# Four stages of a hybrid encoder block: where VectorE and ScalarE work, norms, operand types and order of work

### What is the reference?

```python
def stick_breaking_attention(q, k, v):
    ...
        z = jnp.einsum("bhqd,bhkd->bhqk", q[:, :, q0:q1], kb).astype(jnp.float32) * scale
        ...
        mask = s_pos < t_pos
        log_keep = jnp.where(mask, jax.nn.log_sigmoid(-z), 0.0)
        after = lax.cumsum(log_keep, axis=3, reverse=True) - log_keep
        a = jnp.where(mask, jnp.exp(jax.nn.log_sigmoid(z) + after), 0.0)
        outs.append(jnp.einsum("bhqk,bhkd->bhqd", a.astype(vb.dtype), vb))
    ...

def hybrid_mixer(h, w_in, w_conv, g_conv_out, g_sb_out, w_out):
    ...
    y_conv = rms_norm(short_gated_conv(u, gate_b, gate_c, w_conv), g_conv_out)
    ...
    y_sb = rms_norm(o, g_sb_out.reshape(SB_HEADS, SB_HEAD_DIM)).reshape(bsz, S, SB_WIDTH)
    return jnp.concatenate([y_conv, y_sb], axis=-1) @ w_out

def memory_cross_attention(h, m, w_xq, w_xkv, w_xo):
    ...
    s = jnp.einsum("bqhd,bkhd->bhqk", q, k).astype(jnp.float32) * (XA_HEAD_DIM ** -0.5)
    p = jax.nn.softmax(s, axis=-1).astype(v.dtype)
    o = jnp.einsum("bhqk,bkhd->bqhd", p, v).reshape(bsz, S, XA_WIDTH)
    return o @ w_xo

def moe_ffn(h, w_router, b_router, w_gate_up, b_gate_up, w_down, b_down):
    ...
    def expert_block(args):
        xe, e = args
        gu = xe @ w_gate_up[e] + b_gate_up[e]
        g = jnp.minimum(gu[:, 0::2], SWIGLU_LIMIT)
        up = jnp.clip(gu[:, 1::2], -SWIGLU_LIMIT, SWIGLU_LIMIT)
        glu = g * jax.nn.sigmoid(g * SWIGLU_ALPHA)
        return ((up + 1.0) * glu) @ w_down[e] + b_down[e]
    ...

def reference(...):
        ...
        x = x + hybrid_mixer(rms_norm(x, g_mix[l]), ...)
        x = x + memory_cross_attention(rms_norm(x, g_xattn[l]), rms_norm(mem, g_mem[l]), ...)
        x = x + moe_ffn(rms_norm(x, g_ffn[l]), ...)
    return rms_norm(x, g_final)
```

### Which lines change?

The convolution's norm is made inside the projections: squares on ScalarE, sums over channels by two matmuls with a constant matrix, a root, a reciprocal, and the gain in place. The mixer norms then handle the 8 attention heads alone, and form the inverse root on ScalarE as exp(-0.5 ln). In stick-breaking attention VectorE caps the scores, read from PSUM, at 41 ahead of the exponential, where it capped the exponential at 2^60; the logarithm follows the exponential at once; every fourth high part is made by VectorE. In cross attention the scores and the weighted sum of values use f32r parts instead of float32 operands, which need new splits; the scale is applied to the queries; half of the softmax divisions go to ScalarE. In short items the next item's rows are turned and split before the weight units beside them, and the fourth chunk of activations is turned after the first down product and not after the second. The diff, cut:

```diff
--- before.py
+++ after.py
...
+                    if n == Y_SQUARES:
+                        act.wait_ge(conv_step, 24)
+                        for th in range(2):
+                            for f in range(4):
+                                evacuated(act, index[("b", f, th)])
+                                nc.scalar.activation(squares[th][:, f, :], k.y[:, f, th * N:(th + 1) * N], ACT.Square
+                                                     ).then_inc(squared, 1)
+                    if n == Y_MEANS:
+                        for th in range(2):
+                            act.wait_ge(y_means, th + 1)
+                            nc.scalar.activation(squares[th][:, 1, :], ps[:, th, :], ACT.Sqrt, bias=k.eps[:, 0:1]
+                                                 ).then_inc(y_roots, 1)
...
+                    if n == Y_SCALED:
+                        for th in range(2):
+                            dve.wait_ge(y_roots, th + 1)
+                            nc.vector.reciprocal(squares[th][:, 2, :], squares[th][:, 1, :]).then_inc(y_inv, 1)
+                        for th in range(2):
+                            dve.wait_ge(y_inv, th + 1)
+                            for f in range(4):
+                                here = k.y[:, f, th * N:(th + 1) * N]
+                                nc.vector.scalar_tensor_tensor(out=here, in0=here, scalar=wc[:, 3, f:f + 1],
+                                                               in1=squares[th][:, 2, :], op0=ALU.mult, op1=ALU.mult
+                                                               ).then_inc(y_scaled, 1)
+                        dve.wait_ge(y_scaled, 8)
...
+                    if n == Y_MEANS and groups[g - 2][0] == n and groups[g - 3][0] != n:
+                        pe.wait_ge(means_made, 1)
+                        for half in range(2):
+                            pe.wait_ge(y_sums, 3 * half + 3)
+                            nc.tensor.matmul(ps[:, half, :], mean[:, :], squares[half][:, 0, :], start=True, stop=True
+                                             ).then_inc(y_means, 1)
...
+        def hi_on_dve(n):
+            return n % 4 == 3
...
-                        act.wait_ge(z_done, i + 1)
-                        if i >= NB:
-                            act.wait_ge(sp_done, i - NB + 1)
-                        nc.scalar.activation(E[:, i % NB, c0:N], z(i)[:, c0:N], ACT.Exp).then_inc(e_done, 1)
+                        act.wait_ge(cap_done, i + 1)
+                        nc.scalar.activation(E[:, i % NB, c0:N], E[:, i % NB, c0:N], ACT.Exp
+                                             ).then_inc(e_done, 1)
+                        act.wait_ge(e_done, i + 1)
+                        nc.scalar.activation(E[:, i % NB, c0:N], E[:, i % NB, c0:N], ACT.Ln, bias=1.0
+                                             ).then_inc(l_done, 1)
                     n = i - LAG - 1
                     if 0 <= n < NS:
                         c0 = steps[n][4]
@@ -663,13 +719,7 @@
                             act.wait_ge(av_done, n - NB + 1)
                         nc.scalar.activation(A[:, n % NB, c0:N], z(n)[:, c0:N], ACT.Exp).then_inc(a_done, 1)
                     n = i - 1
-                    if 0 <= n < NS:
-                        c0 = steps[n][4]
-                        act.wait_ge(cap_done, n + 1)
-                        nc.scalar.activation(E[:, n % NB, c0:N], E[:, n % NB, c0:N], ACT.Ln, bias=1.0
-                                             ).then_inc(l_done, 1)
-                    n = i - 2
-                    if 0 <= n < NS:
+                    if 0 <= n < NS and not hi_on_dve(n):
...
-                        dve.wait_ge(e_done, i + 1)
-
-                        nc.vector.tensor_scalar(E[:, i % NB, c0:N], E[:, i % NB, c0:N], 2.0 ** 60, None, ALU.min
+                        dve.wait_ge(z_done, i + 1)
+                        if i >= NB:
+                            dve.wait_ge(sp_done, i - NB + 1)
+                        nc.vector.tensor_scalar(E[:, i % NB, c0:N], z(i)[:, c0:N], 41.0, None, ALU.min
                                                 ).then_inc(cap_done, 1)
...
-                        dve.wait_ge(part_hi_done, n + 1)
+                        if hi_on_dve(n):
+                            if n >= NB:
+                                dve.wait_ge(cum_done, n - NB + 1)
+                            dve.wait_ge(sp_done, n + 1)
+                            nc.vector.tensor_tensor(sp_hi(n, c0), S[:, n % NB, c0:N], S[:, n % NB, c0:N], ALU.max
+                                                    ).then_inc(part_hi_dve, 1)
+                            dve.wait_ge(part_hi_dve, n // 4 + 1)
+                        else:
+                            dve.wait_ge(part_hi_done, n - n // 4 + 1)
...
+                def inverses(th):
+                    act.wait_ge(ss_done, G * (th + 1))
+                    nc.scalar.activation(log[:, th, :], ps[0:R, th, :], ACT.Ln, bias=k.eps[0:R, 0:1]
+                                         ).then_inc(log_done, 1)
+                    act.wait_ge(log_done, th + 1)
+                    nc.scalar.activation(inv[:, th, :], log[:, th, :], ACT.Exp, scale=-0.5).then_inc(inv_done, 1)
+
+                squares(0)
                 act.wait_ge(turned, 1)
                 nc.scalar.copy(spread[:, :, :], ps[0:R, 2:2 + G, 0:P]).then_inc(table_done, 1)
+                conv_high(0)
+                inverses(0)
+                squares(1)
+                inverses(1)
+                conv_high(1)
+                for n in range(2 * G):
                     act.wait_ge(out_done, n + 1)
+                    nc.scalar.copy(k.act_hi[:, 4 + n % G, cols(n // G)], out[:, n % 4, :]).then_inc(head_hi, 1)
...
-                reciprocals(0)
-                for n in range(16):
-                    f, th = n % 8, n // 8
-                    if n == 4:
-                        reciprocals(1)
-                    dve.wait_ge(spread_done, G * th + group(f) + 1)
-                    if n >= 2:
-                        dve.wait_ge(lo_done, n - 1)
-                    nc.vector.scalar_tensor_tensor(out=out[:, n % 2, :], in0=src(f, th), scalar=gt[:, f:f + 1],
-                                                   in1=ps[:, 2 + group(f), :], op0=ALU.mult, op1=ALU.mult
-                                                   ).then_inc(out_done, 1)
-                    if n:
-                        low(n - 1)
-                low(15)
...
+                conv_low(0)
+                conv_low(1)
+                conv_low(2)
+                conv_low(3)
+                dve.wait_ge(g_in, 16)
+                for n in range(4):
+                    scaled(n)
+                for n in range(4):
+                    conv_low(4 + n)
+                for n in range(4):
+                    head_low(n)
+                    scaled(4 + n)
+                for n in range(4, 8):
+                    head_low(n)
...
-                        act.wait_ge(nm_done, i + 1)
+                        act.wait_ge(max_done, i + 1)
                         if i >= 4:
                             act.wait_ge(turned, i - 3)
-                        nc.scalar.activation(p[:, i % 4, :], ps[:, 4 + i % 2, 0:MEM], ACT.Exp, scale=scale,
-                                             bias=st[:, 1, i:i + 1], accum_out=st[:, 2, i:i + 1]
+                        nc.scalar.activation(p[:, i % 4, :], ps[:, 4 + i % 2, 0:MEM], ACT.Exp,
+                                             bias=st[:, 0, i:i + 1], accum_out=st[:, 1, i:i + 1]
                                              ).then_inc(exp_done, 1)
-                    n = i - 2
+                    n = i - 1
+                    if 0 <= n < NSX and n % 2 == 0:
+                        act.wait_ge(inv_done, n + 1)
+                        nc.scalar.activation(p[:, n % 4, :], p[:, n % 4, :], ACT.Copy, scale=st[:, 2, n:n + 1]
+                                             ).then_inc(p_act, 1)
+                    if 1 <= i < 3:
+                        nc.scalar.copy(mv_hi[:, i - 1, :], k.mv[:, i - 1, :]).then_inc(mv_hi_done, 1)
+                    n = i - TURN
                     if 0 <= n < NSX:
-                        h, t = steps[n]
-                        u = n // 4
                         act.wait_ge(turned, n + 1)
-                        if u >= 2:
-                            act.wait_ge(o_done, 2 * (u - 1))
-                        nc.scalar.copy(pt[:, u % 2, :, (t % 4) * P:(t % 4 + 1) * P],
-                                       ps[:, 6 + n % 2, 0:MEM].rearrange("p (m c) -> p m c", m=2)
-                                       ).then_inc(pt_done, 1)
-                    n = i - 3
+                        if n >= 8:
+                            act.wait_ge(o_done, 2 * (n // 4 - 1))
+                        nc.scalar.copy(pt_part(pt_hi, n), turned_bank(n)).then_inc(pt_hi_done, 1)
...
-                        nc.vector.reduce_max(st[:, 0, i:i + 1], ps[:, 4 + i % 2, 0:MEM], AX).then_inc(max_done, 1)
```

(123 more changed lines are left out.)

224 lines of the change are left out of this document (140 added, 84 removed).

### What did one profiled run look like?

How to read it: one execution, slowest core, us unless ns; L and a number is a source line. 1 busy time by engine, 2 the same in 40 slices (tenths; PEclk the granted TensorE clock), 3 DMA queues, 4 the chain that set the end, 5 groups by cost and what they waited for, 6 DMA issues and landing times. The chain is left out here.

```text
span 2668.2 us, 40362 instructions
## 1 busy us (share of the span) xinstructions
PE 2474.8 (93%) x13454; PEld 2091.5 (78%) x13455; DVE 1780.5 (67%) x2499; ACT 1518.6 (57%) x2042; POOL 318.0 (12%) x321
## 2 busy tenths in 40 slices
PE   7999979987899895999999999999999999999993
PEld 7888955536786684889888897899799899978782
DVE  6241178865304426888788887977978877879794
ACT  6201178863214312676766766766766766667674
POOL 0000033420000001021110201011011111010100
PEclk9999989998899995999999999999999999999996
DMA  8311100004210233898988989987988888899994
GB/s 268 111 48 48 32 1 1 1 1 166 86 41 0 90 111 106 290 313 254 308 267 296 313 253 303 314 264 234 349 276 259 277 284 264 253 295 320 296 319 169
DMA packets 362884, 525.48 MB, mean 197 GB/s; under 512 B 13633, under 2 KB 306498, under 8 KB 362274
## 3 DMA queue, kind: packets, MB, share of 16 engines
q1 hardware_dynamic: 351634, 485.56, 54.8%
q0 software_dynamic: 11184, 39.07, 6.2%
HBM read 485.39 MB, written 39.19 MB: 197 GB/s over the span
## 5 line engine op out<-in xcount | busy, mean ns | idle before, releaser
L1518 ACT CAST first_w_hi<-w_raw 128x2048 fp32r<-128x2048 f32 x256 | 518.4, 2048 | 51.1 <-PE ps L1929 51.1
L1891 PE MATMUL ps<-e_x_parts,first_w_hi 128*128 128x320 f32 x1824 | 477.6, 349 | 0.0
L1891 PEld LDWEIGHTS ps<-e_x_parts,first_w_hi 128*128 128x128 f32 x1824 | 343.6, 188 | 0.4
L1524 DVE TENSOR_TENSOR first_w_lo<-w_raw,first_w_hi 128x2048 fp32r<-128x2048 f32 x130 | 296.9, 2284 | 0.0
L1524 DVE TENSOR_TENSOR e_more_lo<-w_raw,first_w_hi 128x2048 fp32r<-128x2048 f32 x130 | 296.7, 2283 | 0.0
L1524 DVE TENSOR_TENSOR e_more_lo<-e_more_raw,e_more_hi 128x2048 fp32r<-128x2048 f32 x129 | 294.3, 2282 | 0.0
L1889 PE MATMUL ps<-e_x_parts,first_w_lo 128*128 128x160 f32 x1216 | 286.9, 236 | 1.2 <-DVE e_x_parts L1554 1.2
L1889 PE MATMUL ps<-e_x_parts,e_more_lo 128*128 128x160 f32 x1216 | 287.5, 236 | 0.0
L1518 ACT CAST e_more_hi<-e_more_raw 128x2048 fp32r<-128x2048 f32 x130 | 255.5, 1976 | 56.2 <-PE ps L1929 52.9
L1889 PEld LDWEIGHTS ps<-e_x_parts,first_w_lo 128*128 128x128 f32 x1216 | 234.0, 192 | 3.3 <-issue 1.8
L1889 PEld LDWEIGHTS ps<-e_x_parts,e_more_lo 128*128 128x128 f32 x1216 | 231.7, 191 | 0.0
(11 more groups left out here) (325 smaller groups left out, 5591.5 us busy)
## 6 DMA issues: line engine op xcount, KB each, us to landing
w_raw<-in_w_gate_up_dram SPq DMA_DIRECT2D x196, 1024.0 KB, 5.8
e_more_raw<-in_w_gate_up_dram SPq DMA_DIRECT2D x66, 1024.0 KB, 5.3
w_raw<-in_w_down_dram SPq DMA_DIRECT2D x64, 1024.0 KB, 6.1
e_more_raw<-in_w_down_dram SPq DMA_DIRECT2D x64, 1024.0 KB, 7.1
w_raw<-in_w_in_dram SPq DMA_DIRECT2D x12, 1024.0 KB, 5.2
w_raw<-in_w_xkv_dram SPq DMA_DIRECT2D x8, 1024.0 KB, 9.2
mix_y<-in_x_dram SPq DMA_DIRECT2D x8, 512.0 KB, 6.7
w_raw<-in_w_out_dram SPq DMA_DIRECT2D x4, 1024.0 KB, 5.0
```

Of the source, the lines that this page charges most:

```text
L1518: nc.scalar.copy(dst, src).then_inc(hi_done, 1)
L1524: nc.vector.tensor_tensor(dst, src, hi.bitcast(f32), ALU.subtract).then_inc(lo_done, 1)
L1891: last = nc.tensor.matmul(bank, w_hi[s][:, tile], xp[:, kk, :], start=False, stop=(kk == KT - 1), skip_group_check=True)
```

### What were the times without the change?

| what | value |
|---|---|
| median of three runs | 2670.39 us |
| the profiled execution's own time | 2669.98 us |
| its span | 2668.2 us |
| TensorE matmul, busy | 2474.8 us (93%) |
| VectorE, busy | 1780.5 us (67%) |
| ScalarE, busy | 1518.6 us (57%) |
| GpSimd, busy | 318.0 us (12%) |
| TensorE's granted clock, mean of the span | 0.966 of full speed |

### What was expected?

The prediction took TensorE, busy 93% of the span, to set the pace almost everywhere, with gains where it waits or other engines set its pace. 13 + 10 + 7 + 12 - 2 = 40 us gave 2630 us, between 2612 and 2652.

### Faster or slower?

The edit cost 2.0% of the run time.

The changed kernel takes 2723.36 us (median of 4 runs, 2723.14 to 2725.32) against 2670.19 us (median of 4, 2669.95 to 2671.91): a ratio of 1.0199, interval 1.0182 to 1.0217. It is 53 us slower; 40 us faster was forecast. The profiled execution spans 2721.3 us, against 2668.2 us.

The account below looks back on a forecast made before the run.

Parts of the forecast that it names:

- mixer norms: Mixer norms: eight products and the reciprocals leave VectorE, about 17 us of 29 remain; 13 us off the path.
- stick-breaking: Stick-breaking stretch of 221 us, 96 steps: cheaper cap and moved high parts make it 10 us shorter.
- cross attention: Cross attention, TensorE busy 64 of 68 us: f32r products slightly cheaper, negated-maximum step leaves; 7 us gained.
- experts: Experts, 13 short items: turning the fourth chunk earlier removes most of 17.3 us of TensorE waiting; 12 us gained.
- projections: Convolution's norm moved into the projections, where TensorE is full: its two float32 sums cost about 2 us.
- TensorE soon limits again: Stick-breaking: TensorE, busy 199 us there, becomes the limit once VectorE and ScalarE are relieved; hence 10 us gained.
- The cap did get cheaper as reckoned: Stick-breaking: the cap, read from PSUM, falls from 763 ns to about 550, saving 20 us of VectorE.
- The rival that I named: Stick-breaking's logarithm stalls ScalarE some 0.25 us a step, cross attention 10 us longer, experts no gain: about 2680 us; slower 0.03.
- VectorE's quarter of the high parts: Stick-breaking: 24 high parts moved to VectorE, half a microsecond each, relieve ScalarE by 12 us and load VectorE equally.

### Why was the prediction wrong?

It forecast 2630 us (2612 to 2652) as a sum of five terms: 13 us gained in the mixer norms, 10 in stick-breaking, 7 in the cross attention, 12 in the experts, and 2 lost in the projections. The kernel takes 2723.4 us. Three terms (norms, projections, experts) came within 5 us of their size, two have the wrong sign: the cross attention, and stick-breaking, which carries the result.

**Stick-breaking, forecast 10 us shorter, measured 75 us longer: this is the cause of the slower kernel.** The step that failed is "TensorE soon limits again": I compared the work of each engine in the stage (TensorE busy 90% of it, VectorE 85%, ScalarE 84%) and took less work on the last two for a shorter stage, down to TensorE's work. No step looked at who waits for whom. The cap did get cheaper as reckoned (from 763 to 557 ns, 20 us in all). But the cap was moved between TensorE's score and ScalarE's exponential, while the PSUM bank for the next score is freed by a ScalarE operation (the exponential that makes the weights of an earlier step) that stands just ahead of the next capped score's exponential in ScalarE's order. Score, cap, exponential, logarithm and the weights' exponential then follow one another across three engines, 3.32 us in a wide step (512 queries) against 2.63 us before. In the stage VectorE is now idle for 95.5 us waiting for scores, and TensorE for 57.2 us waiting for the bank (12.0 us before). Two runs show it from two sides. With the distance between the two halves of a step set to 3 in place of 4, so that the bank comes free a step earlier, the changed kernel took 2669.9 us. With the cap still executed, at the same 556 ns, but its result read by nobody (which leaves the cap's effect out), it took 2670.3 us. Each gave 53 us back and neither took work away. With the whole old stage it took 2651.3 us, so that some 20 of the 72 us that the stage costs are not explained by these two runs: in each of them the stage is still 20 to 21 us longer than before. The logarithm, which stays behind its exponential on the ring, is a likely part of that, not a shown one.

**The rival that I named had the right direction, by luck: neither its size nor its mechanism held.** I had written that the logarithm, straight behind the exponential that it reads, might stall ScalarE by 0.25 us a step, and that this and a longer cross attention would give about 2680 us. The kernel takes 43 us more than that. The trace after shows 0.03 us between the two (the exponential from 484.55 us, 0.63 us long, the logarithm from 485.21). The weights' exponential, which does not wait for the logarithm, starts 0.09 us before the logarithm ends, so that reading what was just written costs 0.12 us at most. Moving the logarithm away made the kernel slower, 2751.9 us, as VectorE's order then put it in front of the maximum and of the next cap. What costs is not that two operations of one engine are neighbours but that the order of each engine decides what lies on the ring.

**VectorE's quarter of the high parts** was reckoned to shift 12 us from ScalarE. With all of them back on ScalarE the kernel took 2720.3 us, 3 us less than with the change, in runs that spread from 2716.9 to 2725.4 us: neither engine was the limit, so the shift bought nothing. VectorE's sum did not come out either: 20 us less for the cap and 12 more for the high parts were to leave it 8 us less to do in this stage, and it was busy for 6 us more (181 to 187 us), as the high parts took it 16 us and its low parts 9 us more than before.

**Cross attention, forecast 7 us shorter, measured 10 us longer** (12.3 us in the steps, 1.9 us gained in the projection). TensorE does need less: 65.0 us busy from first score to the next stage against 68.1 us. It was the same error at a smaller scale: I took TensorE, busy 64 of 68 us, for the limit, and so its work for the length. After the change it waits 14.3 us for the exponentials and 6.9 us for the new low parts. It is not a clock that the longer stick-breaking stage leaves behind: with the old stick-breaking stage the new cross attention and its projection still took 180.5 us (180.7 in the changed kernel). With the old cross attention put back as well the kernel took 2634.6 us in place of 2651.3, 16.8 us less, 11.5 of them in the stage. Which of the added hand-overs (the low part of the probabilities, the division on ScalarE, two more steps of depth) costs most was not tried.

**The clock.** TensorE's mean granted clock in stick-breaking fell from 0.99 to 0.88. This is not what lengthened the stage: a turn of the ring takes its 3.32 us with the clock at 1.00 (483.06 to 486.38 us). Three stretches of 16 steps in that stage took 48.7 us at 0.94, 49.4 us at 0.91 and 50.1 us at 0.91, so that such a difference of clock goes with 0.7 to 1.4 us, where the change lengthened 16 steps by 11 to 13 us (37.2 us before, at 1.00). With the bank freed a step earlier the clock was back at 0.97, so the drop went with TensorE's waiting.

**What was right.** The mixer norms were to gain 13 us and gained 14.7 (52.0 to 37.3 us). The convolution's norm in the projections was to cost 2 us and cost 2.4. The experts were to gain 12 us and gained 16.7: the 17.3 us of waiting for the fourth chunk's low parts are gone, and the 14 waits for the next item's rows (10.4 us) shrank to one of 3.5 us. With stick-breaking and cross attention both put back, so that these parts alone act, the kernel took 2634.6 us, 36 us less than before. That is 7 us more than the 29 us of these stretches in the changed kernel; 3.6 us of it are one gap of TensorE early in the experts of the changed kernel that the other trace does not have; the profile names no cause for it.

### What carries over to other kernels?

Before an operation is moved to the other side of a hand-over, write down the ring: which buffer the next step needs, which operation frees it, and everything that stands behind that in the order of each engine. The sum of those durations is a floor for the step, and busy shares do not show it; here it rose to 3.3 us, 0.7 of them the cap and 0.5 the logarithm, while VectorE and ScalarE were busy for 6 and 0 us more in a stage that grew by 75. Where such a ring binds, the cheap remedies that worked here are one more step of distance between freeing and use, or an operation off the ring, and an order changed on one engine has to be followed through the orders of the others.

### What did the hardware show that I had not expected?

The cap before, of 128x512 from SBUF to SBUF, took 1.50 us in some steps, 1.00 or 0.46 us in others. GpSimd adds up the terms of later keys at the same time. Rows of the timeline of the kernel before, three caps with the addition beside each, and the maximum that follows the first:

```profile
445.40 1.67 POOL L587 TENSOR_TENSOR stick_later<-stick_later,stick_sp 128x512 f32<-128x512 f32 x1 [0.96 <-DVE stick_sp L705]
...
445.85 1.51 DVE L696 TENSOR_SCALAR stick_e<-stick_e 128x512 f32<-128x512 f32 x1
...
447.28 0.68 DVE L705 TENSOR_TENSOR stick_sp<-ps,stick_e 128x512 f32<-128x512 f32 x1
...
448.04 1.66 POOL L587 TENSOR_TENSOR stick_later<-stick_later,stick_sp 128x512 f32<-128x512 f32 x1 [0.96 <-DVE stick_sp L705]
...
470.69 0.73 POOL L587 TENSOR_TENSOR stick_later<-stick_later,stick_sp 128x256 f32<-128x256 f32 x1 [1.00 <-DVE stick_sp L705]
470.71 1.00 DVE L696 TENSOR_SCALAR stick_e<-stick_e 128x512 f32<-128x512 f32 x1
```

```profile
414.38 0.72 POOL L587 TENSOR_TENSOR stick_later<-stick_later,stick_sp 128x256 f32<-128x256 f32 x1 [1.13 <-DVE stick_sp L705]
...
414.93 0.46 DVE L696 TENSOR_SCALAR stick_e<-stick_e 128x512 f32<-128x512 f32 x1 [0.84 <-ACT stick_e L657]
```

The additions end at 447.07, 471.42 and 415.10 us, the caps at 447.36, 471.71 and 415.39: each 0.29 us after the addition. It is so throughout. All 48 caps of 512 columns begin while an addition runs and end 0.28 to 0.36 us after it. They waited for GpSimd, and about half of the cap's busy time (73.3 us in the stage) was that wait, by an estimate: a cap takes 218 ns at 128 columns and 302 at 256, which makes some 470 ns at 512, and the 48 took 1192 ns in the mean.

This closed a ring in the kernel before as well, of VectorE and GpSimd: the addition (1.67 us) holds the cap, the cap ends 0.29 us later, the maximum follows it, and the next addition starts when the maximum has ended, 2.64 us after the one before. By these rows the pace of 2.63 us in wide steps was the length of this ring. TensorE's records have no gap in those steps either, and no run tells the two limits apart.

From PSUM the cap does not wait. In the kernel with the cap made from PSUM and read by nobody, 22 caps of 512 columns begin while an addition runs, and none takes more than 0.70 us. In the changed kernel it is a low part, which reads two tiles of SBUF, that waits in some steps: 1.65 us from 485.75 us, beside an addition that ends at 486.84, in place of 0.68 us. The Trainium skill, page "GPSIMD Engine Reference", section "Key points", says that GpSimd shares its SBUF interfaces with VectorE, with contention for VectorE instructions in a two-port mode or with two SBUF inputs. The low part agrees with the second case; the cap, which reads one tile, would have to be in the first, and no row names the mode.

Away from GpSimd the cap from PSUM is the slower one: 292 ns against 218 ns at 128 columns, 422 against 302 ns at 256. The Trainium skill, page "VectorE: DVE Perf Modes", section "Why PSUM operands drop a tier", says that a float32 operand in PSUM holds VectorE to one element a cycle. The order of the durations agrees, and so does their growth: 130 ns for 128 more columns from PSUM, 84 ns from SBUF.
